# Mixture of experts with a new order of single and paired experts, and pairs' outputs joined by one-hot products

**Profiler page.** How to read it: one execution, slowest core, us unless ns; L and a number is a source line. 1 busy time by engine, 2 the same in 40 slices (tenths; PEclk the granted TensorE clock), 3 DMA queues, 4 the chain that set the end, 5 groups by cost and what they waited for, 6 DMA issues and landing times. The chain is left out here.

```text
span 3281.2 us, 48141 instructions
## 1 busy us (share of the span) xinstructions
PE 3121.0 (95%) x18751; PEld 2346.5 (72%) x18751; DVE 2092.6 (64%) x2561; ACT 1598.0 (49%) x1943; POOL 211.7 (6%) x202
## 2 busy tenths in 40 slices
PE   8998899999989999999999999999999999999998
PEld 6876567574747474848768777788877776778886
DVE  6745758484848484849478866666438876566544
ACT  4424336464646473737376355444226536444422
POOL 0000001121212121211000000000000000000000
PEclk9999999999999999999999999999999999999999
DMA  4113259999999999998122111222322211123331
GB/s 152 59 33 104 79 198 373 412 399 410 390 407 387 409 388 403 392 406 322 63 87 72 66 46 40 89 97 97 108 73 78 72 65 37 54 87 99 96 106 62
DMA packets 117708, 600.37 MB, mean 183 GB/s; under 512 B 19490, under 2 KB 23090, under 8 KB 67138
## 3 DMA queue, kind: packets, MB, share of 16 engines
q1 hardware_dynamic: 105442, 580.57, 46.6%
q0 software_dynamic: 12096, 17.40, 2.1%
HBM read 582.62 MB, written 27.33 MB: 186 GB/s over the span
## 5 line engine op out<-in xcount | busy, mean ns | idle before, releaser
L2823 DVE TENSOR_TENSOR wl<-raw,wh 128x2048 fp32r<-128x2048 f32 x174 | 397.1, 2288 | 69.8 <-ACT wh L2736 68.9
L2736 ACT ACTIVATE wh<-raw 128x2048 fp32r<-128x2048 f32 x174 | 333.5, 1917 | 134.3 <-PE pu L2634 62.4
L4740 ACT ACTIVATE w_high<-w_raw 128x1024 fp32r<-128x1024 f32 (+1 forms) x112 | 129.0, 1152 | 302.0 <-PE acc L4712 161.1
L2632 PE MATMUL pu<-wh,Xh 128*128 128x512 f32 x640 | 259.8, 406 | 16.2 <-DVE wl L2823 16.2
L4789 DVE TENSOR_TENSOR w_low<-w_raw,w_high 128x1024 fp32r<-128x1024 f32 (+1 forms) x112 | 150.0, 1339 | 180.4 <-PE ps L4670 95.1
L2633 PE MATMUL pu<-wl,Xh 128*128 128x512 f32 x640 | 253.1, 395 | 0.0
L2634 PE MATMUL pu<-wh,Xl 128*128 128x512 f32 x640 | 253.0, 395 | 0.0
L4692 PE MATMUL ps<-x_high,w_high 128*128 128x512 f32 x640 | 249.1, 389 | 0.0
L4693 PE MATMUL ps<-x_low,w_high 128*128 128x512 f32 x640 | 249.0, 389 | 0.0
L3537 PE MATMUL acc<-x_high,w_high 128*128 128x512 f32 x528 | 219.7, 416 | 1.5 <-ACT hq L3946 1.5
L3538 PE MATMUL acc<-x_low,w_high 128*128 128x512 f32 x528 | 207.5, 393 | 1.7 <-issue 1.7
(11 more groups left out here) (920 smaller groups left out, 7208.9 us busy)
## 6 DMA issues: line engine op xcount, KB each, us to landing
raw<-in_exp_w SPq DMA_DIRECT2D x234, 1024.0 KB, 16.1
y<-in_exp_w SPq DMA_DIRECT2D x78, 1024.0 KB
more_raw<-in_exp_w SPq DMA_DIRECT2D x72, 1024.0 KB, 17.4
w_raw<-in_w_in SPq DMA_DIRECT2D x100, 512.0 KB, 3.4
w_raw<-in_w_up SPq DMA_DIRECT2D x80, 512.0 KB, 3.7
w_raw<-in_w_down SPq DMA_DIRECT2D x32, 704.0 KB, 4.0
w_raw<-in_w_out SPq DMA_DIRECT2D x32, 384.0 KB, 3.1
kv_raw<-in_w_mem_kv SPq DMA_DIRECT2D x16, 512.0 KB, 3.8
```

The lines of the kernel that those rows point to most:

```text
L2632: nc.tensor.matmul(o, lh[:, k, :], wh[:, m % PARTS, c], start=(m >= 8 and kh == 0 and kk == 0), stop=False)
L2736: nc.scalar.activation(wh[:, m % PARTS, :], piece, ACT.Copy).then_inc(w_high, 1)
L2823: nc.vector.tensor_tensor(wl[:, m % PARTS, :], slot_of(n, m)[0], wh[:, m % PARTS, :], ALU.subtract).then_inc(w_low, 1)
```

**Old kernel.**

| | us |
|---|---|
| runs | 3282.13, 3282.59, 3287.15 |
| median | 3282.59 |
| span of the profiled execution | 3281.2 |
| first unit begins, in the span | 500.44 |
| last product of the last unit begins | 1557.28 |
| second product tile of the embedding begins | 1587.90 |

**Reference program.**

```python
logits = x2d @ router_w + router_b          # 512 tokens, 32 experts
top_val, top_idx = lax.top_k(logits, 4)
gate = softmax(top_val)
# rows sorted by expert; for each expert's rows:
hg, hl = split(xblk @ w_gu[e] + b_gu[e])    # w_gu 1024 x 2048
hg = minimum(hg, 7.0); hl = clip(hl, -7.0, 7.0)
yb = ((hl + 1.0) * hg * sigmoid(1.702 * hg)) @ w_down[e] + b_down[e]   # w_down 1024 x 1024
ffn = zeros(t, d).at[row_tok].add(yb * row_gate)
h = ALPHA * x + ffn
h = h + sigmoid(h @ ple_gate_w) * (p @ ple_proj)      # the embedding; a norm follows
```

**Modification.**

1. The order becomes *single, pair*, then four times *four singles, pair*, then *three singles, pair*, so that the last unit is a pair. The units are still 20 singles and 6 pairs; five units stand behind a pair. The hardware loop runs twice over ten units, and the code of the rest is written out.
2. A pair's output is not scattered. VectorE makes a one-hot matrix `back_sel` (token against row) at the end of the pair (`place_back`). In the unit behind, ScalarE writes the high part of the pair's output to `y_parts`, VectorE the low part (`weighted_low`, at chunks 3 and 4), TensorE multiplies each of eight tiles of 128 features by the one-hot matrix, high and low, in the two banks of `pd` (`join`, two tiles at the end of chunks 3, 4, 5 and 6), and VectorE adds each to `x` (`take_joined`, two tiles in each of chunks 7, 8, 9 and 10). From the third tile on, a join waits until the tile two ahead of it has been taken. Chunk 8 of that unit, which needs `pd`, waits for the last takes.
3. After the last unit, the load of `y_rows` comes earlier (it waits for the singles' scatters and chunk 6 of the last pair), the turns of `y_rows` alternate with the last pair's eight joins, and the `embedded_tile` products, which filled TensorE's time there, come behind them. The filler products between the turns are gone. The split of `x` moves into the stretch of the embedded tiles.

```diff
+ORDER = "sp" + 4 * "ssssp" + "sssp"
+ROUND_FROM, ROUNDS, ROUND_UNITS, ROUND_WIDE, ROUND_PAIRS = 2, 2, 10, 8, 2
...
                 def unit(n, following):
...
-                    else:
+                    elif not n.behind:
                         scatter(n)
...
                         gather(n.at + 1, 1 - n.odd)
-                        if n.behind:
-                            scatter_right(n)
...
+                def join(pairs, odd, k):
+
+                    if k == 0:
+                        pe.wait_ge(back_placed, pairs)
+                        pe.wait_ge(y_low, pairs * 2)
+                    if k >= 2:
+                        pe.wait_ge(joined_taken, (pairs - 1) * DT + (k - 1))
+                    c = slice(k * P, (k + 1) * P)
+                    nc.tensor.matmul(pd[:, k % 2, :], y_parts[:, odd, c], back_sel, start=True, stop=False)
+                    nc.tensor.matmul(pd[:, k % 2, :], y_parts[:, 1 - odd, c], back_sel, start=False, stop=True).then_inc(joined, 1)
...
+                    if n.behind and kk == 3 and 3 <= m < 7:
+                        join(n.pairs, 1 - n.odd, 2 * m - 6)
+                        join(n.pairs, 1 - n.odd, 2 * m - 5)
...
-                rest.tensor(pe, y_ready)
+                for k in range(DT):
+                    ple.tensor_turn(pe, k)
+                    join(PAIRS, (UNITS - 1) % 2, k)
+                rest.tensor(pe)
                 ple.tensor(pe)
...
+                def take_joined(pairs, k):
+                    dve.wait_ge(joined, (pairs - 1) * DT + (k + 1))
+                    nc.vector.tensor_tensor(x[:, k, :], x[:, k, :], pd[:, k % 2, :], ALU.add).then_inc(joined_taken, 1)
...
                             low_part(n, m)
+                        if n.behind and m in (3, 4):
+                            weighted_low(n.at - 1, 1 - n.odd, m - 3, n.wide)
+                        if n.behind and m in (7, 8, 9, 10):
+                            take_joined(n.pairs, 2 * m - 14)
+                            take_joined(n.pairs, 2 * m - 13)
```

More of the change, by code:

```diff
@@ new lines, in __init__ @@
+    def __init__(self, place, i=0):
+        before = ORDER[:place]
+        singles, self.pair = before.count("s"), ORDER[place] == "p"
+        self.first, self.last = place == 0, place == UNITS - 1
+        self.behind = not self.first and ORDER[place - 1] == "p"
+        self.odd, self.off, self.turn = place % 2, place * CHUNKS, i * (16 * ROUND_UNITS * CHUNKS // RAW)
+        self.at = i * ROUND_UNITS + place
+        self.wide = i * ROUND_WIDE + (singles - self.pair)
+        self.pairs = i * ROUND_PAIRS + before.count("p")
+        self.rank = EXPERTS - 1 if self.first else i * (2 * ROUND_PAIRS) + 2 * before.count("p") if self.pair else i * ROUND_WIDE + (FEW + singles - 1)
+        self.bias = i * (64 * ROUND_WIDE + 128 * ROUND_PAIRS) + (64 * (singles + (not self.pair)) + 128 * (before.count("p") + self.pair))
@@ L2334, in mixture, with run @@
+def all_units(eng, unit):
+    def run(places, i=0):
+        for place in places:
+            unit(Unit(place, i), Unit(place + 1, i) if place + 1 < UNITS else None)
+    run(range(ROUND_FROM))
+    with eng.Fori(0, ROUNDS) as i:
+        run(range(ROUND_FROM, ROUND_FROM + ROUND_UNITS), i)
+    run(range(ROUND_FROM + ROUNDS * ROUND_UNITS, UNITS))
 def mixture(K, a, x, place_y, gates, kept, saved, gain, shift):
@@ L2521, in scatter @@
                     pool.sem_inc(issued, 1)
[L2522 to L2527, removed]
+                    pool.indirect_dma_start(y_rows, bass.IndirectOffsetOnAxis(back[:, 1 - n.odd:2 - n.odd], 0), y[:, 1 - n.odd, :], None,
+                                            bounds_check=S - 1, oob_is_err=False, compute_op=ALU.add).then_inc(scattered, 16)
                 def unit(n, following):
@@ L2904, in unit @@
                             turned_low(n.wide, 0)
-                    if not n.last and not n.pair:
-                        pay(following.at, 1 - n.odd, following.pair)
+                    if n.pair:
+                        place_back(n)
+                    elif not n.last:
+                        pay(following.at, 1 - n.odd)
                 step = Own(dve, step_done)
-                start = Unit(0, 0, EXPERTS - 1, 64, 0, 0, 0, 0, first=True)
+                start = Unit(0)
                 step(nc.vector.tensor_scalar(routed0, gates[:, :, :], 0.0, None, ALU.is_gt))
@@ L2984, in _ @@
                 all_units(dve, unit)
-                turned_low(WIDE - 1, 1)
+                for d in (0, 1):
+                    weighted_low(UNITS - 1, (UNITS - 1) % 2, d, WIDE)
+                for k in range(DT + 1):
+                    if k < DT:
+                        ple.vector_turned(dve, k)
+                    if k:
+                        dve.wait_ge(ple.added, k)
+                        take_joined(PAIRS, k - 1)
                 ple.vector_p(dve)
                 ple.vector_proj(dve)
-                rest.vector(dve, used)
-                dve.wait_ge(used, UNITS * CHUNKS)
+                rest.vector(dve)
                 ple.vector(dve)
@@ L3152, in sync_y, with tensor_turn @@
             sp.dma_start(self.yt[:, j, :], self.a["y_rows"][j * P:(j + 1) * P, :]).then_inc(self.y_in[j], 16)
+    def tensor_turn(self, pe, k):
+        if k >= 3:
+            pe.wait_ge(self.added, k - 2)
+        for j in range(NT):
+            if k == 0:
+                pe.wait_ge(self.y_in[j], 16)
+            mm = self.nc.tensor.transpose(self.bank[k % 3][:, j * P:(j + 1) * P], self.yt[:, j, k * P:(k + 1) * P], self.K.c("ident"))
+        mm.then_inc(self.turned, 1)
     def tensor(self, pe):
@@ L3169, in embedded_tile @@
             mm.then_inc(self.e_made, 1)
-        def turn(k):
-            if k:
-                K.keep_busy(norm.spare, 256)
-            if k >= 3:
-                pe.wait_ge(self.added, k - 2)
-            for j in range(NT):
-                if k == 0:
-                    pe.wait_ge(self.y_in[j], 16)
-                mm = nc.tensor.transpose(bank[k % 3][:, j * P:(j + 1) * P], self.yt[:, j, k * P:(k + 1) * P], K.c("ident"))
-            mm.then_inc(self.turned, 1)
         def tile(n):
@@ L3201, in tensor @@
             embedded_tile(t)
-        for k in range(DT):
-            turn(k)
         for n in range(DT):
@@ L3257, in vector_proj, with vector_turned @@
         self.nc.vector.tensor_tensor(self.v_low[:, :, :], self.v_raw[:, :, :], self.v_high[:, :, :], ALU.subtract).then_inc(self.v_split_l, 1)
+    def vector_turned(self, dve, k):
+        dve.wait_ge(self.turned, k + 1)
+        self.nc.vector.tensor_tensor(self.x[:, k, :], self.x[:, k, :], self.bank[k % 3], ALU.add).then_inc(self.added, 1)
     def vector(self, dve):
```

140 lines of the change are left out of this document (65 added, 75 removed).

**Forecast.** DMA queue, TensorE and VectorE were taken to lie close together, the joins lengthening units behind pairs. Units +20.3 us and end +4.3 made 24.6 on the span of 3281.2, 3305.8; with 1.4 for the median, 3307 us, range 3279 to 3322.

**Outcome.** New time over old: 1.0103, so slower.

The changed kernel takes **3316.49 us** (median of 4 runs, 3313.7 to 3321.39), the kernel before 3282.36 us beside it (4 runs, 3277.73 to 3287.15). The ratio is 1.0103, with a 95% interval of 1.0088 to 1.0118: slower by 1%. The forecast was 3307 us, slower, range 3279 to 3322. The profiled execution took 3315.47 us, with a span of 3313.8.

The account below looks back on a forecast made before the run.

Parts of the forecast that it names:

- The order: Group of four singles and a pair: queue needs 198.2 us, group takes 205.6, so pairs no longer wait for weights.
- The joins: Unit behind a pair: TensorE waits 4.3 and 1.4 us for VectorE's late adds; unit grows from 40.6 to 51 us.
- The loss of clock: TensorE at half clock after a wait: 0.5 us taken per unit behind a pair, up to 1.6 at the end.
- The bound without waits: Unit behind with VectorE further ahead: products and two waits of 1.4 us stay, some 43 to 47 us.
- The pairs: Every pair takes 46.7 us, since the group's 7.4 us left over exceed the 5.7 a pair waited.
- The end: Behind the last unit: joins, then VectorE's low parts, delay the embedded tiles; +4.3 us, at least +2.7.
- The scatters: Six pairs' scatters gone from the weight queue: 0 to 2.6 us each, worth nothing with the queue no longer last.
- The queue as bound: Rival: joins absorbed in slack, units end when weights do, if the unit behind takes 44 us or less; 3273 us, chance 0.11.
- Half the waits: Rival: VectorE gets a lead in the unit behind, join waits half as long, 46 us; 3282 us, chance 0.15.

Follow-up runs that it names:

- The shorter ends: Joined and turned tile summed in one bank: on the changed kernel 3310.56 us, with earlier adds and activation 3282.89, on the order with pairs scattered 3271.29.
- the other end: New order with five pairs scattered, plus each joined and turned tile summed in one bank and low parts behind the fourth and fifth add: 3271.29 us.

**Why the prediction was right, and where it was not.**

**The order.** "If the group takes longer than that by more than 5.7 us, the pairs no longer wait": right. The queue's share falls to 0.98 in the stage, and TensorE idles 0.5 to 1.2 us in four of the six pairs and 2.9 in the last, where it idled 5.4 in the pair of the earlier trace rows. In the third it idles 4.6, 3.06 of it in one wait (see the pairs below).

**The joins.** The mechanism is shown. Waits were forecast as 4.3 and 1.4 us, 5.7 a unit; they are 4.4 and 1.3 in the mean, 5.7 a unit. Moving the adds earlier removes them and 5.5 us of the unit, moving them later makes them 21.4. The unit behind was forecast at 51 us and is 51.15. That the sum is so close is in part luck: the unit without joins takes 39.8 us and not the 40.6 taken, and the joins cost 11.4 and not 10.4. The loss of clock, put at 0.5 us, is one place where they cost more: TensorE is busy 43.2 us in a unit of the changed kernel and 41.5 in the same unit with the earlier adds. The forecast rested on the order of VectorE's queue: the Trainium skill says the same on the page PSUM — Partial Sum Buffer, section Engine vs sequencer instructions, that VectorE's queue is strictly first in, first out. The trace agrees: the adds begin at 608.39, where the low part ends, though the first join began at 599.8.

The split inside the unit was less right. The bound without waits was put at 43 to 47 us because of products and two remaining waits; it is 46, but neither of the two remaining waits is in it; VectorE, busy 44.7 of 46.0 us, is the likelier reason.

**The pairs.** This step missed: "I take 46.7 for every pair". The six take 286.7 us, not 280.2, 47.8 in the mean. Five are 46.8 to 47.5 long, with a short wait ahead of their last chunk even now; one, at the turn of the hardware loop, is 50.9 and ends with a wait of 3.06 us with no releaser (the row at 1002.33), part of which the unit behind it, the shortest of the five, gives back. Whether the loop causes that wait was not tried. The window of this pair:

```profile
951.43:1002.33 50.90, 46.33 (x230) 15.79 (x230) 8.23 (x16) 8.35 (x11) 4.81 (x6) 1.00 1.01 407
```

This term carries 6.5 of the 9.5 us by which the median exceeds the forecast, and it takes the measured 3316.49 us to the upper edge of the 3298 to 3316 that the forecast gave itself. The other units together lie 0.7 below their terms, and the rest is the end, what follows it, and the median's distance from the span.

**The end.** The place was right, the size not: "I take the upper, +4.3 us", measured +6.2. The embedded tiles were put 16.0 us behind the units' end and begin 15.8 behind it. But the loss of clock was put at up to 1.6 us: their 48 products, put at 10.9, take 13.9 us here (from 1598.73 to 0.23 behind the start at 1612.43), 3.0 more, the first of them at a clock of 0.50. And 1.1 us pass from there to the first product tile, where 0.6 was put. The shorter ends come 2 to 4 us earlier, 1.6 us of the best by a clock that stayed up; TensorE's own products, and a wait without a releaser, hold the rest.

**The scatters.** Put at 0 to 2.6 us of the queue each, with 3 us taken for all; the groups with and without them show no price at all.

**The rivals.** The queue as bound was put at 3273 us for units behind of 44 us or less; with 39.8 the two kernels that reach it take 3273.07 and 3269.49. (At 43.2 us, without the adds, it is 3280.51, though its stage, 1045.9 us, is near the 1044.1 without joins.) So that rival's price was about right, and its condition was what the joins broke. By the rule of the Trainium skill named with it (Perfetto Trace Analysis, section Identifying the Most-Contended Engine: improve the most contended engine first), as the prediction reads it, taking scatters off the full queue should have paid; the runs don't bear that out, 1038.7 us of units with scatters against 1044.1 without. Half the waits was put at 46 us and 3282; the earlier adds give 45.7 us and 3288.87, 7 us more; in its trace the pairs are 7.0 us and the end 1.7 us above their terms again.

**What to carry to other kernels.**

When work is moved from a transfer to an engine, look up in that engine's program order what stands ahead of it, and follow from there who waits: the same eight adds make a unit of 46, 51 or 73 us by their place alone. Ask separately what each half of a change is worth, since here the new order with the five pairs scattered as before is the fastest kernel measured (0.9956 of the one before; with the other end, 0.9964, it is not told apart), and the joins that came with the order cost more than it gains. That a transfer rides on a full queue does not show that it costs something: two runs, with and without it, do.

**What the runs showed of the hardware.**

Scattering a pair's rows into memory in two accumulating transfers cost the weight queue nothing that can be seen: 2.744 us a chunk with it, 2.758 without, while the rate stood at 400 and 397 GB/s. A wait on TensorE can cost more than its own length: in the kernel with the latest adds, waits of 21.4 us a unit came with a mean clock of 0.86 and 7.7 us more of busy time for the same products than in the kernel with the earlier adds. It need not: behind waits of 1.98 and 2.08 us, the same 48 products ran at a mean clock of 0.88 in one kernel and 1.00 in another.
